# Matmuls of a tile of ones ahead of the first product, and a new order of the first casts

### Which function is being tuned?

```python
h = jnp.concatenate([meta, x], axis=1)      # 272 x 2048
hn = rms_norm(h, pre_norm_g[0])             # h * rsqrt(mean(h * h) + eps) * gain
proj = hn @ w_in                            # 2048 x 8192, split in q, k, v, g
```

### What was edited?

- VectorE fills `rs` with ones as its first instruction, and `eps_ready` counts it (ScalarE waits for 3 where it waited for 2).
- TensorE begins with `busy_begin`: when the ones are there, 14 calls of a matmul of `rs` with itself (128 x 256 columns, into bank 7), 4 more when the first half of slot 0 is cast, and 4 more when the first operand tile is made.
- ScalarE casts both halves of slot 0 ahead of the first operand; the squares and the slots 1 to 3 are taken in another order, two of the four squares last.
- VectorE subtracts both halves of slot 0 ahead of the first low parts, makes four pairs of low parts ahead of slot 1, and does slot 3 behind the first sum of squares in place of around all of them.
- `begin_sums` moves from between the halves of slot 3 into the second half: the outputs run in the order 2, 3, 0, 1 and it stands ahead of output 0, so behind 12 of the half's 24 matmuls.

```diff
@@ begin_dve
     lo_part(c, dve, 0, 0)
+    lo_part(c, dve, 0, 1)
     low(0)
-    lo_part(c, dve, 0, 1)
     low(1)
+    for q in range(2, 4):
+        low(q)
     split_lo(c, dve, 1)
-    for q in range(2, 6):
+    for q in range(4, 6):
         low(q)
     split_lo(c, dve, 2)
     for q in range(6, PAIRS):
         low(q)
-    lo_part(c, dve, 3, 0)
-    h_squares_dve(c, dve, st, 0, cols)
-    lo_part(c, dve, 3, 1)
+    h_squares_dve(c, dve, st, 0, cols, lambda: split_lo(c, dve, 3))
@@ begin_act
     hi_part(c, act, 0, 0)
+    hi_part(c, act, 0, 1)
     act.wait_ge(c.sem("params_in"), 16)
     operand(0)
-    hi_part(c, act, 0, 1)
-    squares(0)
     operand(1)
     split_hi(c, act, 1)
+    operand(2)
+    squares(0)
+    split_hi(c, act, 2)
+    operand(3)
     squares(1)
-    operand(2)
+    split_hi(c, act, 3)
     squares(2)
-    operand(3)
-    split_hi(c, act, 2)
     squares(3)
-    split_hi(c, act, 3)
@@ h_squares_dve
         st.did(dve.tensor_tensor(four(0), four(0), four(g), ALU.add))
+        if between and g == 1:
+            between()
@@ attn_pe
+def busy_begin(c, t, pe):
+
+    pe.wait_ge(c.sem("eps_ready"), 1)
+    keep_busy(c, pe, 14, t["rs"], 7)
+    pe.wait_ge(c.sem("hi_done"), 1)
+    keep_busy(c, pe, 4, t["rs"], 7)
+    pe.wait_ge(c.sem("x_hi_ready"), 1)
+    keep_busy(c, pe, 4, t["rs"], 7)
+
 def attn_pe(c, t, pe):
     ps, S = c.ps, c.sem
+    busy_begin(c, t, pe)
...
                     products(c, pe, 3, c.xa, tiles, outs, slice(0, ROWS), False, False, ready=6, halves=(0,), used=False)
-                    begin_sums()
-                    products(c, pe, 3, c.xa, tiles, outs, slice(0, ROWS), False, True, ready=6, halves=(1,))
+                    products(c, pe, 3, c.xa, tiles, outs, slice(0, ROWS), False, True, ready=6, halves=(1,), before={0: begin_sums})
@@ attn_dve
+    dve.memset(t["rs"][:], 1.0).then_inc(S("eps_ready"), 1)
     dve.memset(c.small[:, 0:1], EPS).then_inc(S("eps_ready"), 1)
@@ program, ScalarE
-            act.wait_ge(S("eps_ready"), 2)
+            act.wait_ge(S("eps_ready"), 3)
```

More of the change, by code:

```diff
@@ L466, in boundary_dve, with h_squares_dve @@
     low(PAIRS - 1)
-def h_squares_dve(c, dve, st, b, cols):
+def h_squares_dve(c, dve, st, b, cols, between=None):
     four = lambda g: c.y[:, 4 * g:4 * g + 4, cols]
```

### What did one profiled run look like?

How to read it: one execution, slowest core, us unless ns; L and a number is a source line. 1 busy time by engine, 2 the same in 40 slices (tenths; PEclk the granted TensorE clock), 3 DMA queues, 4 the chain that set the end, 5 groups by cost and what they waited for, 6 DMA issues and landing times.

```text
span 2436.2 us, 50868 instructions
## 1 busy us (share of the span) xinstructions
PE 2415.2 (99%) x21776; PEld 2366.9 (97%) x21776; DVE 1609.8 (66%) x1913; ACT 1201.0 (49%) x1689; POOL 115.0 (5%) x68
## 2 busy tenths in 40 slices
PE   8999999999999999999999999999999999999999
PEld 8999999999999999999999999999999999999987
DVE  6666677748566498586576545587666666666684
ACT  5444455545344475464455334554444444444564
POOL 0000000002600002002100000000000000000000
PEclk9999999999999999999999999999999999999999
DMA  6444434355555555252444655455555555555543
GB/s 240 158 160 163 157 139 160 137 178 168 187 181 185 188 198 193 106 190 89 162 151 156 225 181 185 173 195 190 182 182 187 189 189 182 183 187 189 207 173 138
DMA packets 59092, 425.57 MB, mean 175 GB/s; under 512 B 6576, under 2 KB 6704, under 8 KB 8400
## 3 DMA queue, kind: packets, MB, share of 16 engines
q1 hardware_dynamic: 58464, 421.68, 48.4%
q0 software_dynamic: 496, 1.90, 0.3%
HBM read 419.23 MB, written 4.33 MB: 174 GB/s over the span
## 4 chain that ended last, share of the span: by engine, by line
PE 94%; DVE 4%; ACT 1%; issue 0%; DMA 0%; DVEq 0%; SPq 0%; ACTq 0%
PE banks L244 27%; PE banks L246 27%; PE banks L245 27%; PE banks L298 2%; DVE weights_lo_sb L207 1%; PE banks L300 1%; PE banks L299 1%; PE banks L2432 1%; PE banks L2433 1%; PE banks L2434 1%; PE banks L794 1%; PE banks L607 0%; PE banks L810 0%; PE banks L1442 0%; PE banks L1512 0%; PE banks L1520 0%
## 5 line engine op out<-in xcount | busy, mean ns | idle before, releaser
L244 PE MATMUL banks<-xa_hi_sb,weights_hi_sb 128*128 128x256 f32 (+3 forms) x4290 | 1219.9, 284 | 10.5 <-DVE xa_lo_sb L337 9.4
L246 PE MATMUL banks<-xa_hi_sb,weights_lo_sb 128*128 128x256 f32 (+3 forms) x4290 | 1210.2, 282 | 0.0
L245 PE MATMUL banks<-xa_lo_sb,weights_hi_sb 128*128 128x256 f32 (+3 forms) x4290 | 1208.2, 282 | 0.0
L207 DVE TENSOR_TENSOR weights_lo_sb<-raw_weights_sb,weights_hi_sb 128x1024 fp32r<-128x1024 f32 x786 | 935.4, 1234 | 262.4 <-ACT weights_hi_sb L186 256.8
L186 ACT CAST weights_hi_sb<-raw_weights_sb 128x1024 fp32r<-128x1024 f32 x786 | 779.8, 1047 | 554.1 <-DMA raw_weights_sb<-weights 553.6
L244 PEld LDWEIGHTS banks<-xa_hi_sb,weights_hi_sb 128*128 128x128 f32 x4290 | 807.3, 188 | 14.0 <-issue 11.3
L245 PEld LDWEIGHTS banks<-xa_lo_sb,weights_hi_sb 128*128 128x128 f32 x4290 | 809.9, 189 | 0.2
L246 PEld LDWEIGHTS banks<-xa_hi_sb,weights_lo_sb 128*128 128x128 f32 x4290 | 808.3, 188 | 0.0
L244 PE MATMUL banks<-xb_hi_sb,weights_hi_sb 128*128 128x256 f32 (+1 forms) x688 | 196.7, 286 | 0.6 <-DVE o_sb L1076 0.3
L246 PE MATMUL banks<-xb_hi_sb,weights_lo_sb 128*128 128x256 f32 (+1 forms) x688 | 195.1, 284 | 0.0
L245 PE MATMUL banks<-xb_lo_sb,weights_hi_sb 128*128 128x256 f32 (+1 forms) x688 | 194.9, 283 | 0.0
(11 more groups left out here) (469 smaller groups left out, 2273.7 us busy)
## 6 DMA issues: line engine op xcount, KB each, us to landing
raw_weights_sb<-weights SPq DMA_DIRECT2D x393, 1024.0 KB, 4.8
h_sb<-h SPq DMA_DIRECT2D x4, 544.0 KB, 8.2
h_aside<-h_sb SPq DMA_DIRECT2D x1, 2176.0 KB, 11.1
h_sb<-h_aside SPq DMA_DIRECT2D x1, 2176.0 KB, 11.0
out<-y_sb SPq DMA_DIRECT2D x4, 512.0 KB, 2.7
conv_gate_sb<-ple_gain POOLq DMA_DIRECT2D x1, 512.0 KB, 4.6
conv_value_sb<-ple_gain POOLq DMA_DIRECT2D x1, 512.0 KB, 7.4
masks_sb<-consts_rw POOLq DMA_DIRECT2D x1, 448.0 KB, 3.6
```

What stands on the lines that cost most here:

```text
L207: dve.tensor_tensor(c.w_lo[n % RAW][:, half], c.raw[n % RAW][:, half], c.w_hi[n % RAW][:, half].bitcast(F32), ALU.subtract).then_inc(c.sem ...
L244: pe.matmul(out, w_hi[:, k, a], x_hi[:, tile, cols], start=begin, stop=False)
L245: pe.matmul(out, w_hi[:, k, a], x_lo[:, tile, cols], start=False, stop=False)
L246: done = pe.matmul(out, w_lo[:, k, a], x_hi[:, tile, cols], start=False, stop=end)
```

### How long did it take before?

| | |
|---|---|
| median of three runs | 2438.39 us (2438.06 to 2440.25) |
| the profiled execution | 2437.88 us |
| its span | 2436.2 us |
| TensorE busy | 2415.2 us (99%) |
| VectorE, ScalarE busy | 1609.8 us (66%), 1201.0 us (49%) |
| longest wait of TensorE | 9.4 us, ahead of its first matmul |

### What did the forecast say?

Bound by TensorE's queue: 10.4 us of calls at full clock replace 8.2 us of empty time, +2.2 us; 2438.39 + 2.2 = 2440.6, said as 2440.5, range 2437.7 to 2443.0 us.

### Faster or slower?

Change in run time: +0.12%.

The changed kernel takes 2440.97 us (median of 20 runs, 2440.37 to 2442.42) against 2438.28 us of the kernel before (20 runs, 2437.37 to 2440.25): a ratio of 1.0012, 95% interval 1.0006 to 1.0017. So it is 2.7 us slower, where 2.2 were forecast: a loss of 0.1%, small but clear, since the interval lies above 1 and the slowest run of before is faster than the fastest of the changed kernel. The sum was near, but it was made of one part that was forecast a little too large and one that wasn't seen at all.

What follows compares the result with a forecast made beforehand.

Steps and rivals of the forecast that it cites:

- What bounds the kernel: Whole span: TensorE is busy 2415.2 of 2436.2 us; only the first matmul's start and the first ones' speed move the end.
- 44 records: Calls ahead of the first product: 22 calls, each two matmul records, 10.4 us at the full clock.
- 0.236 us a record: Step between records of the calls at the full clock, taken from six records in 1.56 us at the boundary.
- 0.425 us at the lower clock: Estimated step between records of the calls before the clock rises, scaled from the 272-column matmuls.
- x = 5.5 us: Time from TensorE's begin of work until its clock rises; the calls end at 11.58 + 0.445 x, so 14.03 us.
- The new order costs nothing and brings nothing by itself: ScalarE and VectorE feeding slots 0 to 3: operands stay ahead of TensorE by 3.4 us at the least.
- 0.9 us of slack behind the later sums: Fourth output of slot 4: its wait for the lambda copy had 2.4 us of slack; sums 1.5 us later leave 0.9.
- From slot 4 on the program is the same and hangs on TensorE: Everything from slot 4 to the end: unchanged, so the begin's 2.2 us delay reaches the end.
- The first one: Rival at the begin: calls fit under the loads, products run at the full clock: -1.8 us, 2436.6; chance 10%.
- The second: Rival at the begin: clock already up at program start, no slow stretch: -0.3 us, 2438.1; chance 4%.
- The third: Rival at the begin: calls don't raise the clock, 24 products follow at the lower clock: +10.5 us, 2448.9; chance 6%.
- About 0.2%, or 4.9 us, is what a measurement can tell from no change: Whole kernel time: smallest distinguishable difference, as the runs themselves lie 2.2 us apart.

Runs made afterwards that it cites:

- wide calls: The changed kernel with 3 + 1, 4 + 1 or 5 + 1 calls of 512 columns in place of its 22: 2437.23, 2436.76 and 2436.89 us.
- calls alone: The kernel before plus the tile of ones and the 22 calls, in the old order and with the sums in their old place: 2441.35 us.
- narrow calls: The changed kernel with 28 + 6 + 6 calls of 64 columns in place of 14 + 4 + 4 of 256: 2448.29 us.
- 4 + 1 wide ones: The changed kernel with 4 + 1 calls of 512 columns ahead of the first product, 10 records: 2436.76 us.
- 3 + 1 calls: 3 + 1 calls of 512 columns: in the changed kernel 2437.23 us, in the old order 2438.26 us, with the new order and early sums 2437.74 us.

### Why was the prediction right, point by point?

- **What bounds the kernel** held: TensorE's queue, in which a shift at the head reaches the end. Nothing between slot 4 and the scan changed the 1.6 us.
- **44 records** held (x44 in the timeline, against the earlier trace rows), and so did the start at 1.2 us and the gapless run through the two inner waits.
- **0.236 us a record** was too much: 0.216 measured. The six records of the earlier trace rows have a longer first step, as the first product here has (13.49 to 13.81 us): of their 1.18 us, 0.32 for that one leaves 0.215 for each of the other four. Some 30 records at the full clock make 0.6 us of it, the main part of 13.49 against 14.03 us.
- **0.425 us at the lower clock**, which was scaled, held: 0.427.
- **x = 5.5 us** held in this profile: about 5.8. Over the profiles it was 3.5 (calls of 128 columns), 3.5 to 4.5 (wide calls), 4.6 (half the calls), 5.2 (calls alone, and products behind the narrow calls), 6.1 (no calls). So it differs from profile to profile by up to 2.6 us, at 0.445 us each, and the near agreement has luck in it. Where the calls or products have to take it the times scatter more: 2.0 us over the runs of the changed kernel and 2.5 with no calls, against 0.6 with 22 calls of 128 columns and 0.8 with 4 + 1 wide ones, where it falls into calls that end early. That the scatter comes of x is a reading.
- **The new order costs nothing and brings nothing by itself** held: +0.6 us without calls, within the first product's 0.8; no wait of TensorE in slots 0 to 7 in the changed kernel. The low parts of slot 3 were begun at 23.20 us for a use at about 31.8, the squares summed at 28.84:

```profile
23.20 2.36 DVE L207 TENSOR_TENSOR weights_lo_sb<-raw_weights_sb,weights_hi_sb 128x1024 fp32r<-128x1024 f32 x2
25.48 2.61 DVE L474 TENSOR_TENSOR y_sb<-y_sb 128x1088 f32<-128x1088 f32 x2
28.12 0.72 DVE L477 TENSOR_TENSOR y_sb<-y_sb 128x544 f32<-128x544 f32 x1
...
40.06 0.16 DVE L1063 COPY lam_sb<-banks 128x2 f32<-128x2 f32 x1
```

- **0.9 us of slack behind the later sums** held: this copy ends at 40.22 us, and the fourth output of slot 4 begins 12 + 18 products behind 37.37 (the product that follows the sums, for before), at 41.22 us: 1.0 us.
- **"From slot 4 on the program is the same and hangs on TensorE"** is the step that failed. The program is the same, its place in TensorE's stream isn't: 2.1 us in the scan, which no row of before shows, as there the place in question lies behind the burst (51 + 22 records is 73 of 64) among longer matmuls. In the profiled pair, for which the 2.2 were worked out, the begin gave +1.6 in their place and the scan +2.1 in place of nothing, 3.7 in all; the medians lie only 2.7 apart. The right time is in part luck: a begin that was taken too long and a scan that was taken as unchanged.
- **The rivals.** The first one's price was right and its condition wrong for this kernel: calls that end before 10.1 us do give it, as half of them show (begin -2.0 us, -1.8 forecast). The second, that the clock is up when the program starts, fell: the first records are 0.427 us apart. The third, that the calls don't raise the clock, fell for 256 columns, but is what happened with 64.
- **"About 0.2%, or 4.9 us, is what a measurement can tell from no change"** was too coarse: with 20 runs of each kernel a loss of 2.7 us stands clear of the scatter.

### What carries over to other kernels?

Work that warms TensorE must fit, its stretch at the lower clock included, into the time in which TensorE would stand idle: count records, not calls, and let it end just before the first operand, with no long gap behind it. Few wide matmuls add fewer instructions than many narrow ones, and here the narrowest (64 columns) didn't bring the clock up at all. Code that is put ahead of an unrolled program moves all that follows in the instruction stream; after such an edit look in dense bursts of short instructions for idle time that no semaphore explains, and if it is there, try another number of instructions ahead before changing the burst.

### What did the runs show of the hardware that was not expected?

- Stalls of TensorE of 0.5 to 0.84 us without any semaphore, bound to a place in its instructions: behind 30 and 39 records of two bursts with 44 records added (four kernels with different begins), behind 51 and 61 with 22, behind 61 and 63 of the first one with 12 and 10; with 8 one of 0.2 us or less just behind the burst, with 0 and 80 none.
- Matmuls of 64 columns against 128 x 128 F32 weights, one behind the other for 17 us, left the clock at 1.2 GHz; 22 calls of 128 columns had it up after 3.5 us, those of 256 after 4.6 to 5.8.
- Behind idle times of 2.1 to 2.4 us (the three kernels with 3 + 1 calls) the clock was at the lower level again, behind gaps of 0.5 and 1.33 us it was not. The kernels with the longer gap also had less work ahead of it, and these are single profiles: that the gap alone decides isn't shown.
- The granted clock's column showed the fall (0.51 in the stretch above), but it stood at 1.00 through the slow stretch at the program's begin in every kernel; that first rise was to be read only from the steps between matmuls.
